# GpSimd splits each gated convolution tile behind a later step of the prompt attention

## The diff under test

GpSimd waits, before each of the four splits, until VectorE has scaled the probabilities of the first 5, 8, 11 and 14 steps of the prompt attention. The splits themselves, their order and all that reads them stay as they are.

```diff
+SPLIT_BEHIND = (5, 8, 11, 14)
...
             pool.wait_ge(s_cT, 1)
             for t in range(CT):
                 pool.wait_ge(s_ta, CT + 2 + t)
+                pool.wait_ge(s_pn, PROBS[SPLIT_BEHIND[t]])
                 pool.tensor_copy(actH[t], yC[:, t, :]).then_inc(s_cvh, 1)
                 pool.wait_ge(s_cvh, t + 1)
                 pool.tensor_tensor(actL[t], yC[:, t, :], actH[t].bitcast(F32), ALU.subtract).then_inc(s_cvl, 1)
```

## What the kernel has to compute

```python
u, q, kc, vc, ks, vs, kw, vw, gt = mixer_in(hp, pos_p, g_pre_mix[l], w_in[l])
cy = conv_tail(dwconv(pad(u), conv_w[l], conv_b[l]), conv_ln_g[l], conv_ln_b[l])   # silu(layer_norm(y))
o = nsa_prompt(q, kc, vc, ks, vs, kw, vw, gt, cmp_k, cmp_v)
hp = layer_out(hp, cy, o, *out_w)
# layer_out: mix = concat([cy, o]) @ w_out; h = x + rms_norm(mix); f = relu(rms_norm(h) @ w_up)**2 @ w_down
# nsa_prompt, window and selected branch: p = masked_softmax(q k^T / 8); o = gate * (p @ v)
```

## Where the time went without the edit

| what | value |
| --- | --- |
| device time, median of 3 runs | 768.7 us (768.63 to 768.88) |
| profiled execution: its own time, its span | 767.65 us, 765.8 us |
| busy share of the span: TensorE, VectorE, ScalarE, GpSimd | 97%, 61%, 33%, 41% |
| the four splits in GpSimd's stream: start of the first cast to start of the last subtraction | 254.1 to 260.6 us |
| one cast `cH<-yC`, one subtraction `cL<-yC,cH` (median of 4) | 620 ns, 1282 ns |
| VectorE `sms<-sms` at 284.71 us | 0.16 us |
| eight transposes L1983 started at 258.80 us, and at 271.72 us | 1.95 us, 1.06 us |
| half of the output projection that first reads `cH` and `cL` starts | 327.7 us |

### One profiled run, no edit

One profiled execution on the slowest core, in us unless ns is written; L12 is line 12 of the kernel. 1 busy time (PEld: TensorE's weight loads), 2 busy tenths in 40 slices (PEclk: granted clock), 3 DMA queues, 4 the chain that ended last, 5 costly groups with the idle time before them and its releaser, 6 DMA issues.

```text
span 765.8 us, 14916 instructions
## 1 busy us (share of the span) xinstructions
PE 741.8 (97%) x6227; PEld 698.5 (91%) x6227; DVE 468.5 (61%) x689; ACT 250.1 (33%) x457; POOL 316.3 (41%) x130
## 2 busy tenths in 40 slices
PE   8999999999999998999999999999999999999993
PEld 7999999988898765699999999999999999999992
DVE  5999978788859788822495343800035777633136
ACT  6422522244556787742433222200002122210021
POOL 1100000123201300004426587677676786786674
PEclk9999999999999899999999999999999999999997
DMA  9532420356733941101413213343313223223103
GB/s 360 182 110 105 136 101 16 113 204 199 252 101 120 297 15 56 56 2 59 163 56 118 103 56 110 117 158 110 110 56 110 79 86 110 74 93 110 55 1 112
DMA packets 25042, 85.51 MB, mean 112 GB/s; under 512 B 7216, under 2 KB 12896, under 8 KB 17760
## 3 DMA queue, kind: packets, MB, share of 16 engines
q1 hardware_dynamic: 17760, 62.13, 24.5%
q0 software_dynamic: 3456, 16.78, 6.5%
q10 hardware_dynamic: 3776, 5.89, 2.1%
HBM read 80.51 MB, written 8.47 MB: 116 GB/s over the span
## 4 chain that ended last, share of the span: by engine, by line
PE 89%; DVE 5%; ACT 3%; issue 1%; DMA 1%; SPq 0%; DVEq 0%; ACTq 0%
PE PA L1557 28%; PE PB L1557 28%; PE PB L1880 5%; PE PB L1568 2%; PE PA L1568 2%; PE PR L1983 2%; PE PR L1732 2%; PE PS L1753 1%; PE PS L2020 1%; PE PA L1935 1%; DMA wraw<-wblk_dram 1%; PE PS L1957 1%; PE PA L1717 1%; PE PR L1659 1%; DVE smx L1363 1%
## 5 line engine op out<-in xcount | busy, mean ns | idle before, releaser
L439 POOL TENSOR_TENSOR wH<-wraw,zero 128x2048 fp32r<-128x2048 f32 x29 | 105.3, 3631 | 110.5 <-PE PB L1557 87.0
L442 POOL TENSOR_TENSOR wL<-wraw,wH 128x2048 fp32r<-128x2048 f32 x29 | 139.6, 4812 | 2.3
L1459 DVE TENSOR_TENSOR hL<-h,hH 128x520 f32 (+1 forms) x32 | 64.6, 2021 | 47.1 <-ACT hH L904 47.1
L902 ACT ACTIVATE h<-rl 128x520 f32<-128x520 f32 x32 | 20.4, 638 | 209.3 <-DVE rl L1454 208.6
L1020 DVE SCALAR_TENSOR_TENSOR yC<-uP,vec,yC 128x512 f32<-128x512 f32 (+1 forms) x135 | 84.3, 686 | 0.1
L1557 PE MATMUL PA<-hL,wH 128*128 128x260 f32 x240 | 67.7, 282 | 0.0
L1557 PE MATMUL PB<-hL,wH 128*128 128x260 f32 x240 | 67.7, 282 | 0.0
L1557 PE MATMUL PA<-hH,wL 128*128 128x260 f32 x240 | 67.7, 282 | 0.0
L1557 PE MATMUL PA<-hH,wH 128*128 128x260 f32 x240 | 67.7, 282 | 0.0
L1557 PE MATMUL PB<-hH,wL 128*128 128x260 f32 x240 | 67.7, 282 | 0.0
L1557 PE MATMUL PB<-hH,wH 128*128 128x260 f32 x240 | 67.7, 282 | 0.0
(11 more groups left out here) (517 smaller groups left out, 2321.1 us busy)
## 6 DMA issues: line engine op xcount, KB each, us to landing
wraw<-wblk_dram SPq DMA_DIRECT2D x46, 1024.0 KB, 4.7
xT<-x_fm_dram SPq DMA_DIRECT2D x4, 520.0 KB, 5.0
xT<-x_fm_dram SPq DMA_DIRECT2D x1, 2080.0 KB, 12.9
y_fm_dram<-xT SPq DMA_DIRECT2D x8, 260.0 KB
rkw<-cwk_dram SPq DMA_DIRECT2D x8, 256.0 KB, 2.7
s_win_dram<-cwk_dram ACTq DMA_DIRECT2D x1, 2044.0 KB
s_win_dram<-cwv_dram ACTq DMA_DIRECT2D x1, 2044.0 KB
p_rows_dram<-ktok ACTq DMA_DIRECT2D x4, 256.0 KB, 2.9
```

What stands on the lines that cost most here:

```text
L439: pool.tensor_tensor(wH[1 - s][:, :], wraw[s][:, :], zero[:, :].broadcast_to([P, BW]), ALU.add)\
L442: pool.tensor_tensor(wL[1 - s][:, :], wraw[s][:, :], wH[1 - s][:, :].bitcast(F32), ALU.subtract)\
L902: act.activation(h2[c % 2][:, :], rl[c % 2][:, :], ACT.Square).then_inc(s_h2, 1)
L1459: dve.tensor_tensor(lo, h2[c % 2][:, :], hi.bitcast(F32), ALU.subtract).then_inc(s_hl, 1)
```

## Timing with the edit

The changed kernel took 766.48 us (median of 11 executions, 765.54 to 767.46) beside 767.77 us for the kernel before (11 executions, 767.24 to 768.88). The profiled execution took 765.54 us with a span of 763.7 us, where before they were 767.65 and 765.8 us. The kernel before was measured more often here than for the table of the kernel before: 767.77 us is the median of 11 executions, 768.7 us was that of three of them.

The account below looks back on a forecast made before the run. The prediction saw a chain of waits alternating between TensorE, VectorE and ScalarE, with GpSimd off it but holding VectorE up. With 0.6 us lost and 0.5 won it gave 768.8 us, no change, range 767.6 to 770.1 us.

Parts of the forecast that it names:

- VectorE operations inside SBUF wait for a subtraction of GpSimd, reductions out of PSUM do not: Beginning of the prompt attention: the sums' operation, 1.25 instead of 0.16 us, loses about 1.1 us, the scaling about as much.
- little of that reaches the end, since TensorE runs at half its clock there and has only 0.40 us of idle: At the beginning, before the transposes that wait for the scaling: 0.5 us taken off; up to 0.6 more if clock returns earlier.
- without GpSimd's load the spell could vanish, then up to 2.9 us are won, 765.8 us; I expect neither: Faster side: first half-clock spell at the beginning vanishes, up to 2.9 us won, 765.8 us; faster given 0.10.
- the splits cost 0.1, 0, 0.3 and 0.2 us in their new places: In the tight middle, subtractions delay VectorE against its idle time; third covers the attention output's split; 0.6 us lost in sum.
- the strongest slower case is a new half-clock spell in the middle: New waits thin out TensorE's work until its clock halves; about 2 us more, 771.2 us; slower given 0.10.

## Afterwards

### Why the prediction was wrong

The forecast was 768.8 us, no change: about 0.5 us won at the beginning of the prompt attention and 0.6 us lost in the middle. The changed kernel took 766.48 us beside 767.77 us, ratio 0.9977 (0.9969 to 0.9984), and in a second measurement 767.25 beside 768.11 us, ratio 0.9985 (0.9975 to 0.9995). Of the 2.3 us between forecast and result, 0.9 us is the starting value: the forecast counted from 768.7 us, the median of three executions of the kernel before, and the median of 11 was 767.77 us. The other 1.4 us is the effect of the change, 0.1 us lost in the forecast and 1.3 us won in the measurement.

The main cause of the gain is that GpSimd's subtractions held VectorE at the beginning of the prompt attention, where TensorE waits for VectorE, and no longer do so behind later steps. That is worth 2.0 us when TensorE's clock is full there: with TensorE kept busy by extra transposes, so that the granted clock was 1.00 in both profiles, the transposes that wait for the held scalings started at 263.86 us with the splits at the beginning and at 261.91 us with the splits spread, and the medians were 767.62 and 765.60 us. A spell, a stretch in which TensorE's granted clock is 0.50 (1.2 GHz) instead of 1.00 (2.4 GHz), can hide it: in the one profile of the changed kernel that had a spell there, the output projection began at 327.85 us, in the kernel before at 327.70 us.

- Step *VectorE operations inside SBUF wait for a subtraction of GpSimd, reductions out of PSUM do not* (here SBUF holds the operands and PSUM the products of TensorE): right. VectorE's operation on the sums took 1.25 us before and 0.17 us after, the eight scalings behind it 3.24 us and 2.14 us, while reductions kept 1.2 us. The Trainium skill, "SBUF — State Buffer", section "SBUF: two separate sides", calls the port pair that the two engines share "an **exclusive lock**, not a bandwidth split", taken for a whole instruction by the one that starts first; it says this of a VectorE operation in a mode that uses both pairs of ports, or with two inputs in SBUF. No run here shows the mode of an operation, but in their times the traces agree: held operations end as the GpSimd operation ends, for example at 260.02 us with a subtraction that ended at 259.99 us.

- Step *little of that reaches the end, since TensorE runs at half its clock there and has only 0.40 us of idle*: this failed. It took the half-clock spell of one profiled execution (258.0 to 264.8 us) for a property of the kernel. Of five further profiles of either kernel or a variant of it without extra transposes, four had a spell, which began between 258.1 and 263.5 us and lasted from 3.4 to 10.2 us, and one had none. When it lies where the forecast saw it, the forecast comes out: the kernel before and the changed one, both with a spell from 258 to 265 us, began the output projection at 327.70 and 327.85 us and took 767.65 and 767.77 us. That is in part luck, as both terms were too large: in this pair the changed kernel led by only 0.05 us before its second split (reductions at 277.65 and 277.70 us; it had begun the stretch 0.20 us later), and it lost 0.17 us at the fourth. When the spell does not come in the changed kernel, the same change gives 2.1 us (765.54 beside 767.65 us). What the forecast missed is that the low clock and the wait for VectorE cover each other. The kernel before lost next to nothing by its spell, since TensorE waits for the held VectorE there at a full clock too (output projection at 327.70 us with the spell, at 327.68 us in the kernel with extra transposes and none), while the changed kernel lost 2.3 us by one (327.85 and 325.58 us). The median lies between, and 16 of the 23 executions of the changed kernel took less than 767.24 us, the shortest of the 74 of the kernel before. The Trainium skill, "TensorE: Matmul & The Clock Gate", section "What's actually happening", says that what gates the clock runs free of the kernel, so that the same kernel meets the change of clock at different points; the moving start agrees.

- Step *without GpSimd's load the spell could vanish, then up to 2.9 us are won, 765.8 us; I expect neither*: the changed kernel's first profile looked just like it, 765.54 us at a full clock. The near match of the number is luck: the 2.9 us were taken off 768.7 us, and against the profile of the kernel before 2.11 us were won. And GpSimd's load was not the reason. A second profile of the changed kernel had the clock at 0.50 with GpSimd idle, and with twelve casts of GpSimd in the stretch, from 254.2 to 262.4 us, the clock stayed at 1.00 until 263.5 us.

- Step *the splits cost 0.1, 0, 0.3 and 0.2 us in their new places*: the first three cost nothing, the fourth 0.17 us, so that 0.2 us were lost and not 0.6. The third was mis-sized most: a split of attention outputs by VectorE, with one operand in PSUM and one in SBUF, ran side by side with a subtraction of GpSimd, and both kept their length (0.69 and 1.29 us). That the places matter is shown by the kernel with all four splits behind the fifth step of the prompt attention: there four scalings took 3.78 instead of 1.38 us, and the kernel took 768.55 us beside 768.11 us for the one before.

- Step *the strongest slower case is a new half-clock spell in the middle*: no profile of the changed kernel had a clock under 1.00 from 277 to 328 us. (Its price does not add up either: about 2 us on 768.8 us would be 770.8 us, and 771.2 us was named.)

Right, then, were the mechanism on VectorE and its size there (1.1 us on the sums and 1.1 us on the scalings); wrong was the share that reaches the end, and by it the sum.

What stays open is why the spell comes at one time and not at another, and whether the hold makes it longer. In the only profile with a spell of over 7 us (the kernel before, 770.37 us) TensorE waited 1.73 us for the held VectorE within the spell, and of 63 executions of the kernel before one had a mean granted clock above 0.992, while 6 of the 23 of the changed kernel had 0.993 to 0.995. This fits a hold that feeds the spell. Against it, with casts of GpSimd in the stretch TensorE waited 2.43 us right before the clock fell, and that spell lasted only 3.4 us. It is not shown either way.

### What to carry to other kernels

An engine that is off the chain of waits can still hold one that is on it: look for an operation of a few elements that takes as long as its neighbour's large one and ends with it. Such work belongs beside operations that it did not hold (here reductions out of PSUM) and spread out, so that each hold falls into idle time; in one block it cost about as much as at the start (2.3 and 2.0 us). A stretch in which the clock is low in one profile should be costed at both clocks before it is used to write a gain off.

### What the runs showed of the hardware

- GpSimd casts in a row hold VectorE's scalings too (3.91 instead of 2.14 us for eight of 128x128). It goes the other way as well: a cast that ran beside a VectorE subtraction of two SBUF tiles took 0.94 instead of 0.62 us.
- In the kernel before, in the four microseconds before its clock fell from 2.4 to 1.2 GHz, TensorE had waited only once, for 0.74 us, and then done products of 8 columns. The changed kernel had the same wait and the same products in both profiles, and its clock fell in one and not in the other. With 10 or 18 transposes of 0.13 us put into that stretch and behind it, both profiles showed 2.4 GHz from 240 to 328 us, and the scatter of the kernel before went down from 2.7 to 0.6 us (that of the changed kernel from 2.6 to 1.6 us, over six executions).
